# Expert weights by pairs of rows instead of runs of eight, in a two-block transformer kernel on one Trainium2 core

## The chip, the cores and the metric

The kernel runs as one program on one core of a Trainium2 chip. The metric is the device time of one execution in microseconds (us); the median of three runs of the kernel before is 2499.73 us (2496.23 to 2500.72). All data is fp32; some matmuls use the fp32r form on operands split into a high and a low part.

## The reference

Two blocks follow one another on 256 tokens of width 1024. The first block (two layers of feed-forward, convolution, pooling and differential attention) is not touched by the change. The second block has two layers; each ends with a hierarchical mixture of experts. Of 32 experts a token takes two of the eight in its best group. The part that matters:

```
def hier_moe(xf, w_rg, b_rg, w_re, b_re, w1, w3, w2):
    ...
    def expert_block(args):
        xblk, e = args
        return (jax.nn.silu(xblk @ w1[e]) * (xblk @ w3[e])) @ w2[e]
    yb = lax.map(expert_block, (xb, block_exp)).reshape(R, D)
    out = jnp.zeros((T + 1, D), yb.dtype).at[row_tok].add(yb * row_gate[:, None].astype(yb.dtype))
```

w1 and w3 are 1024 x 512 per expert, w2 is 512 x 1024; that is 6 MB per expert and 201 MB per layer, each byte of which is used once. Layer 0 routes 512 rows (256 tokens and 256 context rows), layer 1 routes 256.

## The kernel before

The text of the kernel is one program per engine, joined by semaphores; the order on each engine is written out by hand. SyncE (SP) issues the weight loads, TensorE (PE) the products, ScalarE (ACT) and VectorE (DVE) bring results out of PSUM, GpSimd (POOL) gathers token rows.

Expert stage `moe(m)`, once per layer. Every one of the 32 experts gets one block of 64 token slots. Each block has six loads of 1 MB: w1 and w3 in two halves each (`part(wt, e, h)`, lines 612 to 614 and its callers), w2 in two halves. The loads go to a ring of 12 slots (`expert_raw`), in the tiles `raw`, `expert_ahead` and `work`; two pairs go to `expert_once`. The first twelve and more are issued while the stage before still runs. After that `block_loads` issues a load as soon as PE has released the slot that it overwrites: `expert_load` waits for `expert_done`, which PE raises by one per panel used. All loads go through SP's one queue in the order of use.

A matmul contracts over the 128 partitions, so each half of w1 gives four pieces of weights of 128 x 512 (`up_half`, kk = 4h + j). Which rows of w1 stand in which partition is free, as long as the token rows are turned in the same order. Before the change partition p holds rows 8p to 8p+7, so one partition's share of a half is four rows, one run of 8 KB in memory, and every second run of 8 KB belongs to the other half. w2 is held the same way with four rows per partition, two of them (8 KB) in each half.

The token rows are turned in these places, each of which picks every eighth element of a row (every fourth for w2):

- `first_rows` (line 1168): the rows of experts 0 and 1 are not gathered but made by a product of all token rows (`hrow`, as the stationary operand) with one-hots, 8 times `nt` matmuls of 128 x 128 by 128 columns. `nt` is 4 in layer 0 and 2 in layer 1. It runs once per layer, ahead of the first expert.
- `turn` (line 1190): 8 transposes of the 64 gathered rows `xg` per expert.
- `turn_gu` (line 1207): 4 transposes of the 128 x 512 result of the up products `gusb` per expert, for w2.
- The extra blocks (line 1317 on), for experts with more than 64 rows.

The order on PE per expert (`block_of`): up products of b (L1197, L1199), the turn of b+1, down products of b-1 (L1215), the spreading of b-2 into token rows (L1268), turn_gu of b. Ahead of the loop stand norm_T (line 753), the router, the first one-hots on DVE (L2561, L2563) and first_rows; then ACT copies the turned rows (L1840), and the up products of expert 0 begin, with `slot_table` (L1180) between their halves. `xT` is filled from PSUM by copies that are the same for each order.

The diff touches the views `part`, `first_load`, `once_load` and `extra_loads` on SP's side and the turns on PE's side. Each half of w1, as it stands:

```
w1, w3 = (A[n][m].rearrange("e (p k) n -> p e (k n)", k=KD) for n in ("w1_2", "w3_2"))
return wt[:, bass.ds(e, 1), h * 2048:(h + 1) * 2048]
```

Of the kernel before, what the change touches and what calls it, by code (L numbers as in the profile page):

```python
# [30 lines left out]
P = 128  # L31
D = 1024
KD = D // P
# [26 lines left out]
POOL_WINDOWS = (2, 4, 8, 16)  # L60
TILES = (4, 2)
BLK = 64
EXTRA = (16, 8)
BLOCKS = tuple(EXPERTS + e for e in EXTRA)
HEADS2 = 16
# [55 lines left out]
def build(nc, A, out):  # L121
# [10 lines left out]
    with ExitStack() as ctx:  # L132
# [46 lines left out]
        ps = ctx.enter_context(nc.psum_tensor("ps", [P, 8, BANK], F32))  # L179
# [9 lines left out]
        ident, tri, iota = k("ident"), k("tri"), k("iota")  # L189

        hrow = w(R0, 4096).rearrange("p (t d) -> p t d", t=4)
# [109 lines left out]

        less_sinks = rt[:, 0:HEADS2]


        xg = w(R0, 2048).rearrange("p (b n) -> p b n", b=2)
        xT = w(R3 + 5120, 1024).rearrange("p (b n) -> p b n", b=2)
        first_onehot = w(R1, 512).rearrange("p (t b n) -> p t b n", t=4, b=2)
        gusb = w(R0 + 3072, 1024).rearrange("p (b n) -> p b n", b=2)
# [202 lines left out]
        def expert_raw(m, x):  # L511

            if x < RAW:
                return raw[:, (SPLIT_PANELS[m] + x) % RAW, :]
            if x < RAW + 2 * SPLIT:
                return ahead[:, x - RAW, :]
            return w(R3 + (x - RAW - 2 * SPLIT) * KD * PC, KD * PC)

        def once_raw(i):

            return once[:, i // 2, i % 2 * KD * PC:(i % 2 + 1) * KD * PC]

        def extra_raw(m, x):

            return expert_raw(m, x if x < RAW else x + 2 * SPLIT)
# [41 lines left out]
        def _(sp):  # L567
# [55 lines left out]
                ffn(2 * l + 1, A["ffn2_w_gate"][l], A["ffn2_w_up"][l], A["ffn2_w_down"][l])  # L623

            def moe(m):
                w1, w3 = (A[n][m].rearrange("e (p k) n -> p e (k n)", k=KD) for n in ("w1_2", "w3_2"))
                w2 = A["w2_2"][m].rearrange("e (p c) n -> p e (c n)", c=4)

                def part(wt, e, h):

                    return wt[:, bass.ds(e, 1), h * 2048:(h + 1) * 2048]

                def expert_load(y, back, x, src):

                    sp.wait_ge(expert_done, MAIN * m + y - back + 1)
                    first_load(x, src)

                def first_load(x, src):
                    sp.dma_start(expert_raw(m, x).rearrange("p (a n) -> p a n", a=1), src).then_inc(expert_landed[x], 16)

                def once_load(i, src):
                    sp.dma_start(once_raw(i).rearrange("p (a n) -> p a n", a=1), src).then_inc(once_landed, 16)

                def up_part(e, j):
                    return part((w1, w3)[j % 2], e, j // 2)

                def block_loads(e, like, back):
                    for j in range(4):
                        expert_load(up_panel(e, j), back, up_slot(like, j), up_part(e, j))
                    for h in range(2):  # L650
                        expert_load(down_panel(e - 1, h), back, down_slot(like - 1, h), part(w2, e - 1, h))

                def raw_load(j):
                    sp.wait_ge(w_ready, SPLIT_PANELS[m] + j - RAW + 1)
                    first_load(j, up_part(0, j))

                def ahead_pair(p):

                    for x in (4 + p % SPLIT, 4 + SPLIT + p % SPLIT):
                        first_load(x, up_part(1, x - 4) if x < 8 else part(w2, 0, x - 8))  # L660

                def last_up_loads():
                    for j in range(2):
                        first_load(up_slot(2, j), up_part(2, j))

                def once_pair(i):

                    once_load(i, up_part(2, i + 2))
                    once_load(2 + i, part(w2, 1, i))

                po = (G0["even_out"], G0["odd_out"])[m]
                if m == 1:
                    sp.wait_ge(panel_done, G0["odd"] + 6)
                    once_pair(1)
                for j in range(3):
                    raw_load(j)
                if m == 1:
                    sp.wait_ge(o_ready, 16 + 16)
                    last_up_loads()
                sp.wait_ge(panel_done, po + 2)  # L680
                ahead_pair(po + 1)
                raw_load(3)
                sp.wait_ge(panel_done, po + 3)
                ahead_pair(po + 2)
                sp.wait_ge(panel_done, po + 4)
                ahead_pair(po + 3)
                sp.wait_ge(logit_ready, 2 * m + 1)
                once_pair(0)
                if m == 0:
                    once_pair(1)  # L690
                    sp.wait_ge(rows_ready, TILES[0])
                    last_up_loads()
                block_loads(3, 3, 16)
                block_loads(4, 4, 16)
                with sp.Fori(2, EXPERTS // 2 - 1) as i:
                    for v in (1, 2):
                        block_loads(2 * i + v, 4 + v, RING)
                block_loads(EXPERTS - 1, EXPERTS - 1, RING)
                for h in range(2):
                    expert_load(down_panel(EXPERTS - 1, h), RING, down_slot(EXPERTS - 1, h), part(w2, EXPERTS - 1, h))  # L700

                def extra_loads(e):

                    for j in range(4):
                        sp.dma_start(extra_raw(m, j).rearrange("p (a n) -> p a n", a=1),
                                     part((w1, w3)[j % 2], e, j // 2)).then_inc(ex_landed[m], 16)
                    for h in range(2):
                        sp.dma_start(extra_raw(m, 4 + h).rearrange("p (a n) -> p a n", a=1),
                                     part(w2, e, h)).then_inc(ex_landed[m], 16)

                sp.wait_ge(extra_ready, m + 1)
                used = sp.value_load(extra_used[0:1, m:m + 1], min_val=0, max_val=EXTRA[m])
                with sp.If(used > 0):
                    sp.wait_ge(expert_done, MAIN * (m + 1) - 2)
                    extra_loads(sp.value_load(extra_id[0:1, 0:1], min_val=0, max_val=EXPERTS - 1))
                    with sp.Fori(1, EXTRA[m]) as i:
                        e = sp.value_load(extra_id[0:1, bass.ds(i, 1)], min_val=0, max_val=EXPERTS - 1)
                        sp.wait_ge(ex_pe[m], PE_STEPS[m] * i - (PE_STEPS[m] - 4))
                        extra_loads(e)
                    sp.wait_ge(ex_pe[m], PE_STEPS[m] * EXTRA[m])  # L720
                    sp.drain()
                with sp.Else():
                    sp.drain()
# [12 lines left out]
        def _(pe):  # L736
# [399 lines left out]
            def moe(m):  # L1136
# [25 lines left out]
                def first_rows():  # L1162

                    pe.wait_ge(first_ready, m + 1)
                    pe.wait_ge(rows_ready, TILES[0] * m + nt)
                    for kk in range(KD):
                        for t in range(nt):
                            mm = pe.matmul(ps[:, 3 * (kk // 4), kk % 4 * P:(kk % 4 + 1) * P],  # L1168
                                           hrow[:, t, :].rearrange("s (p k) -> s k p", k=KD)[:, kk, :],
                                           first_onehot[:, t, :, :].rearrange("p b n -> p (b n)"),  # L1170
                                           start=t == 0, stop=t == nt - 1)
                        if kk % 4 == 3:
                            mm.then_inc(xgt_ready, 1)
# [11 lines left out]

                def turn(par):

                    rows = xg[0:BLK, par, :].rearrange("s (p k) -> s k p", k=KD)
                    for kk in range(KD):
                        mm = pe.transpose(ps[:, 0, kk * BLK:(kk + 1) * BLK], rows[:, kk, :], ident[0:BLK, 0:BLK])  # L1190
                    return mm

                def up_half(par, h, w1, w3):
# [8 lines left out]

                def turn_gu(par):

                    rows = gusb[:, par, :].rearrange("s (p c) -> s c p", c=4)
                    for c in range(4):
                        mm = pe.transpose(ps[:, 2, c * P:(c + 1) * P], rows[:, c, :], ident)  # L1207
                    return mm

                def down_half(par, h, w2):  # L1210
# [99 lines left out]
                with pe.If(used > 0):  # L1310
# [3 lines left out]
                        pe.wait_ge(sum_added, 2 * (EXPERTS - 2))  # L1314
                    with pe.Fori(0, EXTRA[m]) as i:
                        pe.wait_ge(ex_gathered[m], 16 * i + 16)
                        rows = xg[0:BLK, 0, :].rearrange("s (p k) -> s k p", k=KD)
                        for kk in range(KD):
                            mm = pe.matmul(ps[:, 0, kk * BLK:(kk + 1) * BLK], rows[:, kk, :], ident[0:BLK, 0:BLK],
                                           start=True, stop=True)  # L1320
                        mm.then_inc(ex_pe[m], 1)
                        pe.wait_ge(ex_landed[m], 96 * i + 96)
# [1709 lines left out]
```

## Time and profile before

| | |
|---|---|
| median of three runs | 2499.73 us (2496.23 to 2500.72) |
| the profiled execution, its own time | 2497.31 us |
| its span, first to last instruction | 2495.5 us |
| PE busy, weight loads busy | 93%, 65% |
| DVE, ACT, POOL busy | 51%, 28%, 4% |
| mean granted TensorE clock | 0.972 of full |
| moved by the DMA queues | 673.23 MB, 270 GB/s |
| expert stages | about 1290 to 1815 us and 1970 to 2495 us |

The time of an execution is its span and 1.8 us around it. A slice of the page's 40 is 62.4 us wide. In all windows below, the DMA share is the mean busy share of the core's 16 DMA engines; packets that overlap a little are counted in full, so a queue that never rests shows 1.01 or 1.02.

### The profile page before, as it was taken

How to read it: one execution, taken by the hardware profiler on the slowest of the kernel's cores; microseconds unless marked ns; L12 is line 12 of the kernel's file. 1: busy time of each engine (PE TensorE's matmuls, PEld its weight loads, DVE VectorE, ACT ScalarE, POOL GpSimd, SP SyncE). 2: the span in 40 equal slices, each digit the busy share in tenths (PEclk: the TensorE clock that was granted, in tenths of full speed). 3: DMA queues.
4: the chain of work that ended last, by engine and by line, in shares of the span. 5: the costliest groups of instructions: out<-in, count | busy, mean ns of one | idle time of the engine just before them, and what ended most of it. 6: DMA issues, size and time to landing. Idle time of an engine off the chain costs nothing.

```text
span 2495.5 us, 37267 instructions
## 1 busy us (share of the span) xinstructions
PE 2314.0 (93%) x14806; PEld 1624.4 (65%) x14806; DVE 1281.4 (51%) x2038; ACT 689.8 (28%) x945; POOL 110.7 (4%) x203
## 2 busy tenths in 40 slices
PE   8999999989999989999969999999988789988988
PEld 7888798879888788888765444333375644333333
DVE  5556655555556655572464566555578532111112
ACT  4334543343334543352221110000046411100100
POOL 1000100000000000000000000000000000000000
PEclk9999999999999999999989999999999989999999
DMA  9774538756765367742367999999932479999997
GB/s 327 254 250 147 154 110 272 244 186 226 260 224 160 96 234 270 255 148 88 91 227 288 407 404 411 409 409 409 388 116 85 184 277 410 413 408 410 415 417 307
DMA packets 237088, 673.23 MB, mean 270 GB/s; under 512 B 25709, under 2 KB 165245, under 8 KB 183584
## 3 DMA queue, kind: packets, MB, share of 16 engines
q1 hardware_dynamic: 213584, 642.82, 69.0%
q0 software_dynamic: 8208, 13.46, 1.9%
q10 hardware_dynamic: 15168, 15.16, 1.9%
q8 instruction: 91, 1.49, 0.2%
q14 instruction: 37, 0.30, 0.0%
HBM read 674.57 MB, written 4.29 MB: 272 GB/s over the span
## 4 chain that ended last, share of the span: by engine, by line
PE 68%; DMA 19%; DVE 7%; DVEq 2%; ACT 2%; issue 1%; ACTq 1%; SPq 0%
DMA raw<-in_w 19%; PE ps L739 14%; PE ps L740 14%; PE ps L741 14%; PE ps L1197 10%; PE ps L1215 4%; PE ps L753 2%; PE ps L1268 2%; PE ps L780 2%; DVE w_lo L1969 1%; PE ps L1190 1%; PE ps L1168 1%; PE ps L1207 1%; PE ps L1409 1%; PE ps L1417 1%
## 5 line engine op out<-in xcount | busy, mean ns | idle before, releaser
L1969 DVE TENSOR_TENSOR w_lo<-raw,w_hi 128x2048 fp32r<-128x2048 f32 x180 | 411.1, 2289 | 329.1 <-ACT w_hi L1459 328.6
L739 PE MATMUL ps<-t_hi,w_hi 128*128 128x256 f32 (+1 forms) x1568 | 455.9, 291 | 4.5 <-DVE w_lo L1969 4.4
L1459 ACT CAST w_hi<-raw 128x2048 fp32r<-128x2048 f32 x180 | 342.0, 1905 | 409.4 <-PE ps L741 394.3
L740 PE MATMUL ps<-t_lo,w_hi 128*128 128x256 f32 (+1 forms) x1568 | 453.9, 289 | 0.0
L741 PE MATMUL ps<-t_hi,w_lo 128*128 128x256 f32 (+1 forms) x1568 | 451.0, 288 | 0.0
L739 PE MATMUL ps<-w_hi,t_hi 128*128 128x256 f32 (+1 forms) x1088 | 350.4, 322 | 9.9 <-DVE t_lo L1969 7.7
L741 PE MATMUL ps<-w_hi,t_lo 128*128 128x256 f32 (+1 forms) x1088 | 349.6, 321 | 0.0
L740 PE MATMUL ps<-w_lo,t_hi 128*128 128x256 f32 (+1 forms) x1088 | 349.6, 321 | 0.0
L739 PEld LDWEIGHTS ps<-t_hi,w_hi 128*128 128x128 f32 x1568 | 296.4, 189 | 24.6 <-issue 13.4
L2683 DVE SCALAR_TENSOR_TENSOR work<-ps,work 128x512 f32<-128x512 f32 x64 | 48.0, 751 | 499.2 <-PE ps L1215 499.2
L741 PEld LDWEIGHTS ps<-t_hi,w_lo 128*128 128x128 f32 x1568 | 297.3, 190 | 4.6
L740 PEld LDWEIGHTS ps<-t_lo,w_hi 128*128 128x128 f32 x1568 | 295.9, 189 | 5.6
L1197 PE MATMUL ps<-raw,work 128*64 128x512 f32 x512 | 233.7, 601 | 22.9 <-DMA raw<-in_w 21.3
L1197 PE MATMUL ps<-expert_ahead,work 128*64 128x512 f32 x480 | 222.1, 608 | 23.6 <-DMA expert_ahead<-in_w 23.2
L1199 PE MATMUL ps<-raw,work 128*64 128x512 f32 x512 | 234.2, 602 | 0.0
L739 PEld LDWEIGHTS ps<-w_hi,t_hi 128*128 128x128 f32 x1088 | 209.6, 193 | 27.6 <-DVE t_lo L1969 8.8
L1199 PE MATMUL ps<-expert_ahead,work 128*64 128x512 f32 x480 | 222.6, 609 | 0.0
L741 PEld LDWEIGHTS ps<-w_hi,t_lo 128*128 128x128 f32 x1088 | 208.1, 191 | 14.1
L740 PEld LDWEIGHTS ps<-w_lo,t_hi 128*128 128x128 f32 x1088 | 207.8, 191 | 13.4
L1820 ACT COPY work<-ps 128x512 f32<-128x512 f32 x64 | 37.5, 586 | 524.8 <-PE ps L1199 524.8
L2697 DVE TENSOR_TENSOR x_rows<-x_rows,ps 128x1024 f32<-128x1024 f32 x126 | 147.8, 1215 | 41.2 <-PE ps L1268 41.2
L1197 PEld LDWEIGHTS ps<-raw,work 128*64 128x64 f32 x512 | 65.6, 137 | 152.1 <-issue 146.6
(352 smaller groups left out, 2594.2 us busy)
## 6 DMA issues: line engine op xcount, KB each, us to landing
expert_ahead<-in_w SPq DMA_DIRECT2D x188, 1024.0 KB, 24.2
raw<-in_w SPq DMA_DIRECT2D x128, 1024.0 KB, 23.4
work<-in_w SPq DMA_DIRECT2D x60, 1024.0 KB, 25.6
work<-in_w_mod SPq DMA_DIRECT2D x32, 1536.0 KB, 6.6
raw<-in_ffn_w_gate SPq DMA_DIRECT2D x44, 1024.0 KB, 9.0
raw<-in_ffn_w_up SPq DMA_DIRECT2D x44, 1024.0 KB, 10.1
raw<-in_ffn_w_down SPq DMA_DIRECT2D x44, 1024.0 KB, 4.9
raw<-in_w_in SPq DMA_DIRECT2D x18, 1024.0 KB, 5.3
```

The source lines that it names most:

```text
L739: pe.matmul(dst, a[0], b[0], start=start, stop=False)
L740: pe.matmul(dst, a[0], b[1], start=False, stop=False)
L741: return pe.matmul(dst, a[1], b[0], start=False, stop=stop)
L753: mm = pe.matmul(ps[:, norm_bank(n, s) + j, q * P:(q + 1) * P], norm_source(n)[:, t, kk * P:(kk + 1) * P], diag(n)[:, t, :], start=True, s ...
L780: mm = pe.matmul(ps[32 * q:32 * q + 32, bank + a // BANK, 0:n], cond[:, kk, :], mod_raw[:, q * MOD_Q + a:q * MOD_Q + a + n], start=True, s ...
L1197: first = pe.matmul(ps[0:BLK, 1, :], xT[:, par, kk * BLK:(kk + 1) * BLK], w1[:, j * BANK:(j + 1) * BANK], start=kk == 0, stop=kk == KD - 1)
L1199: mm = pe.matmul(ps[BLK:P, 1, :], xT[:, par, kk * BLK:(kk + 1) * BLK], w3[:, j * BANK:(j + 1) * BANK], start=kk == 0, stop=kk == KD - 1)
L1215: mm = pe.matmul(ps[BLK * half:BLK * half + BLK, 3, :], am[:, par, c * BLK:(c + 1) * BLK], w2[:, j * D + half * BANK:j * D + (half + 1) * ...
L1268: mm = pe.matmul(ps[:, bank + 2 * (t % 2) + half, :], token_onehot[h, slot, t, :], y_parts[h, slot, part, :], start=start and part == 0, s ...
L1459: act.copy(slot(j)[0], src).then_inc(w_hi_ready, 1)
L1969: return dve.tensor_tensor(dst, src, hi.bitcast(F32), ALU.subtract)
L2697: return dve.tensor_tensor(xres[:, t, :], xres[:, t, :], psf[:, at:at + D], ALU.add)
```

## The change

`RUN = 2` is new. Partition p of a half of w1 or w3 now holds, of each 256 rows, rows 2p and 2p+1. A half is 512 rows in a block of 1 MB without holes, in two blocks of 256 rows (q), and one partition's share of each is one run of two rows, 4 KB. Of w2 a half is 256 rows without holes, of which partition p holds rows 2p and 2p+1, one run of 8 KB. The turns follow: a chunk of 128 elements of a token row is picked with a step of two. The destination of every load keeps its place and its size; only the view with which it is written has one more dimension. The number of loads, of matmuls, of waits and their order are the same.

```diff
+RUN = 2
...
+        def row_chunk(rows, kk):
+
+            return rows.rearrange("s (q p j) -> s q j p", q=KD // RUN, j=RUN)[:, kk // RUN, kk % RUN, :]
...
-                w1, w3 = (A[n][m].rearrange("e (p k) n -> p e (k n)", k=KD) for n in ("w1_2", "w3_2"))
-                w2 = A["w2_2"][m].rearrange("e (p c) n -> p e (c n)", c=4)
+                w1, w3 = (A[n][m].rearrange("e (h q p j) n -> p e h q (j n)", h=2, q=4 // RUN, j=RUN) for n in ("w1_2", "w3_2"))
+                w2 = A["w2_2"][m].rearrange("e (h p j) n -> p e h (j n)", h=2, j=2).unsqueeze(3)
...
-                    return wt[:, bass.ds(e, 1), h * 2048:(h + 1) * 2048]
+                    return wt[:, bass.ds(e, 1), h, :, :]
+
+                def panel_at(dst, src):
+
+                    return dst.rearrange("p (a q n) -> p a q n", a=1, q=src.shape[2])
...
-                    sp.dma_start(expert_raw(m, x).rearrange("p (a n) -> p a n", a=1), src).then_inc(expert_landed[x], 16)
+                    sp.dma_start(panel_at(expert_raw(m, x), src), src).then_inc(expert_landed[x], 16)
...
-                                           hrow[:, t, :].rearrange("s (p k) -> s k p", k=KD)[:, kk, :],
+                                           row_chunk(hrow[:, t, :], kk),
...
-                    rows = xg[0:BLK, par, :].rearrange("s (p k) -> s k p", k=KD)
                     for kk in range(KD):
-                        mm = pe.transpose(ps[:, 0, kk * BLK:(kk + 1) * BLK], rows[:, kk, :], ident[0:BLK, 0:BLK])
+                        mm = pe.transpose(ps[:, 0, kk * BLK:(kk + 1) * BLK], row_chunk(xg[0:BLK, par, :], kk), ident[0:BLK, 0:BLK])
...
-                    rows = gusb[:, par, :].rearrange("s (p c) -> s c p", c=4)
+                    rows = gusb[:, par, :].rearrange("s (h p j) -> s h j p", h=2, j=2)
                     for c in range(4):
-                        mm = pe.transpose(ps[:, 2, c * P:(c + 1) * P], rows[:, c, :], ident)
+                        mm = pe.transpose(ps[:, 2, c * P:(c + 1) * P], rows[:, c // 2, c % 2, :], ident)
```

## Rows read from the trace of the kernel before

**Rows 1.** The page: weight loads' busy tenths and GB/s of 40 slices.
```profile
PEld 7888798879888788888765444333375644333333
...
GB/s 327 254 250 147 154 110 272 244 186 226 260 224 160 96 234 270 255 148 88 91 227 288 407 404 411 409 409 409 388 116 85 184 277 410 413 408 410 415 417 307
```

**Rows 2.** The page: the gathers' queue; DMA issues with count, KB each, us to landing.
```profile
q0 software_dynamic: 8208, 13.46, 1.9%
...
expert_ahead<-in_w SPq DMA_DIRECT2D x188, 1024.0 KB, 24.2
...
raw<-in_ffn_w_up SPq DMA_DIRECT2D x44, 1024.0 KB, 10.1
```

**Rows 3.** Windows of PE: stretch, length, busy (count), granted clock, DMA share, GB/s.
```profile
1370.00:1796.00 426.00, 413.22 (x2128) 1.00 1.01 409
2057.00:2477.00 420.00, 387.73 (x1908) 0.98 1.01 411
...
1300.00:1315.00 15.00, 8.64 (x34) 0.62 1.01 424
...
1370.00:1575.00 205.00, 205.00 (x1060) 1.00 1.01 407
```

**Rows 4.** PE's waits in 1370 to 1796, then 2057 to 2477: us, times, longest.
```profile
PE ps L1197 <- DMA expert_ahead<-in_w: 6.4, 8, 1.5
PE ps L1197 <- DMA raw<-in_w: 5.8, 6, 1.3
...
PE ps L1197 <- DMA expert_ahead<-in_w: 16.8, 11, 2.1
PE ps L1197 <- DMA raw<-in_w: 15.5, 11, 2.9
```

**Rows 5.** Timeline at the first expert of layer 0: start, us, engine, line, what.
```profile
1307.95 15.54 PE L1168 MATMUL ps<-work 128*128 128x128 f32 x64 [4.06 <-DVEq L2563]
...
1314.93 1.80 DVE L2609 TENSOR_SCALAR work<-consts,work 128x48 f32<-128x48 f32 x8
...
1324.22 0.64 PE L1197 MATMUL ps<-raw,work 128*64 128x512 f32 x1 [0.73 <-ACT work L1840]
...
1327.89 5.17 SPq L639 DMA_DIRECT2D raw<-in_w  x4
```

**Rows 6.** DMA of 1974 to 1984 and 895 to 900; windows as in rows 3.
```profile
DMA packets 583, 4.27 MB, mean 427 GB/s; under 512 B 63, under 2 KB 63, under 8 KB 63
...
DMA packets 561, 2.10 MB, mean 420 GB/s; under 512 B 48, under 2 KB 48, under 8 KB 561
...
639.00:643.00 4.00, 4.00 (x22) 1.00 1.04 367
895.00:897.00 2.00, 2.00 (x20) 1.00 1.01 414
```

**Rows 7.** Windows of PE, columns as in rows 3: L753, then L1168 three times.
```profile
1284.77:1289.30 4.53, 4.53 (x43) 1.00 0.00 0
1307.90:1311.40 3.50, 3.45 (x14) 0.50 1.04 430
1311.50:1323.40 11.90, 11.90 (x51) 1.00 0.32 136
2005.20:2013.30 8.10, 7.92 (x32) 0.63 0.01 3
```

**Rows 8.** Timeline of PE, columns as in rows 5: contiguous weights, then turns.
```profile
1280.51 9.11 PE L753 MATMUL ps<-work 128*128 128x128 f32 x64 [6.75 <-DVE work L2034]
...
1986.26 5.93 PE L753 MATMUL ps<-work 128*128 128x128 f32 x32 [5.49 <-DVE work L2034]
...
1934.29 1.09 PE L1409 MATMUL ps<-consts,work 128*128 128x128 f32 x8
...
1428.10 1.09 PE L1190 MATMUL ps<-consts,work 64*128 64x64 f32 x8
...
1707.36 0.75 PE L1207 MATMUL ps<-consts,work 128*128 128x128 f32 x4
```

More of the change, by code:

```diff
@@ L638, in first_load @@
                 def first_load(x, src):
-                    sp.dma_start(expert_raw(m, x).rearrange("p (a n) -> p a n", a=1), src).then_inc(expert_landed[x], 16)
+                    sp.dma_start(panel_at(expert_raw(m, x), src), src).then_inc(expert_landed[x], 16)
                 def once_load(i, src):
-                    sp.dma_start(once_raw(i).rearrange("p (a n) -> p a n", a=1), src).then_inc(once_landed, 16)
+                    sp.dma_start(panel_at(once_raw(i), src), src).then_inc(once_landed, 16)
                 def up_part(e, j):
@@ L704, in extra_loads @@
                     for j in range(4):
-                        sp.dma_start(extra_raw(m, j).rearrange("p (a n) -> p a n", a=1),
-                                     part((w1, w3)[j % 2], e, j // 2)).then_inc(ex_landed[m], 16)
+                        src = part((w1, w3)[j % 2], e, j // 2)
+                        sp.dma_start(panel_at(extra_raw(m, j), src), src).then_inc(ex_landed[m], 16)
                     for h in range(2):
-                        sp.dma_start(extra_raw(m, 4 + h).rearrange("p (a n) -> p a n", a=1),
-                                     part(w2, e, h)).then_inc(ex_landed[m], 16)
+                        src = part(w2, e, h)
+                        sp.dma_start(panel_at(extra_raw(m, 4 + h), src), src).then_inc(ex_landed[m], 16)
                 sp.wait_ge(extra_ready, m + 1)
@@ L1316, in moe @@
                         pe.wait_ge(ex_gathered[m], 16 * i + 16)
-                        rows = xg[0:BLK, 0, :].rearrange("s (p k) -> s k p", k=KD)
                         for kk in range(KD):
-                            mm = pe.matmul(ps[:, 0, kk * BLK:(kk + 1) * BLK], rows[:, kk, :], ident[0:BLK, 0:BLK],
+                            mm = pe.matmul(ps[:, 0, kk * BLK:(kk + 1) * BLK], row_chunk(xg[0:BLK, 0, :], kk), ident[0:BLK, 0:BLK],
                                            start=True, stop=True)
```

## The prediction, as put on record before the result was known

> **What bounds the kernel now.** I read the page first: TensorE is busy 93% of the span, but the 40 slices show two plateaus at 404 to 417 GB/s, with the load digit of TensorE falling from 7 or 8 to 3 or 4 [rows 1]. These are the two expert stages, and the expert loads (384 of 1 MB in four tiles; the largest group stands in the rows, 188) take about 24 us from issue to landing, against 10 us for w_up of a feed-forward stage [rows 2]. So next the windows over them: from 1370 to 1796 us and from 2057 to 2477 us the queues are busy all the time (share 1.01) at 409 and 411 GB/s [rows 3]. In the first part of the first stretch TensorE has no gap (205 of 205 us), because it eats loads that were made ahead; the DMA runs at the same rate then, 407 GB/s [rows 3]. Later the waits of TensorE are for weights to land and for nothing else [rows 4]. Each stretch therefore ends when the bytes are through, and TensorE's work inside it can shrink without moving the end; its waits for DMA in the two stretches are 12.2 and 32.3 us [rows 4], which would only grow. What moves the end is the rate of the loads, and the moment at which the stream starts. It starts with the first panel that the first expert releases: SP issues at 1327.89 [rows 5]. Ahead of that stands a serial chain: first_rows on TensorE (line 1168), 15.54 us, then ScalarE's copies (L1840, PE waits 0.73 us for the first), then the first expert product at 1324.22 [rows 5]. The second stage has the same chain with 32 matmuls in 7.92 us [rows 7].
>
> **The change, part one: 4 KB pieces for w1 and w3.** 256 of 384 loads now come as 256 packets of 4 KB instead of 128 of 8 KB; w2 keeps 8 KB. Price of a packet: in 1974 to 1984 us all data packets are expert weights of 8 KB (520 packets above 8 KB, 4.27 MB), and 427 GB/s move with the queues full. In 895 to 900 us all data packets are 4 KB (513, 2.10 MB, a ScalarE queue alone): 420 GB/s, and 414 in the 2 us from 895. Where 1 KB pieces run, 367 GB/s [rows 6]. Per engine and packet that is 8192*16/427 = 307.0 ns, 4096*16/420 = 156.0 ns, 1024*16/367 = 44.6 ns: some 5 to 7 ns of each packet don't depend on its size. So a pair of 4 KB packets takes 312 ns where one of 8 KB took 307.
>
> The bytes of the two full stretches are 426*0.409 + 420*0.411 = 346.9 MB [rows 3]. The gathers on q0 move at most 13.46 MB in 60 calls [rows 2], 0.22 MB beside the 6.29 MB of an expert, so 3.4% of it; 335 MB are weights and two thirds, 223.4 MB, are w1 and w3. At 427 GB/s they take 523.2 us, at 420 GB/s 531.9 us: **+8.7 us**. Bounds: 0 if the new order reads as fast as the old one, and +16.4 us at the 414 GB/s of the two-microsecond window (539.6 us) [rows 6]. I take the five-microsecond row, since it averages over the gaps between loads. Below zero: no row shows it; the old pieces at 427 GB/s run above every 4 KB row, though 409 in the loaded stretch leaves 4% that something else (the gathers, or the order of the addresses) takes. I count from 1370 and 2057 us on, since ahead of these the ring runs full now and then and a slower load is absorbed.
>
> The Trainium skill, "DMA: Bandwidth & Descriptors", section "Why small descriptors are slow (HBM only)", gives each packet a fixed overhead of about 3 cycles on the DMA's internal bus; at that page's 850 MHz it is 3.5 ns for each added packet, by which the sum would be about 27,300 added packets per 16 engines, 1,700 each, 6 us. The rows of the trace, which decide, give 5 ns and 8.7 us; no run here shows the mechanism itself.
>
> SP issues the same number of DMAs. A DMA of 1 KB pieces (1024 of them) is no rarer on this queue in the feed-forward stages, and in the full stretches SP issues six per expert (6.29 MB at 409 GB/s, 15.4 us), so its issue time is hidden behind a backlog of 24 us [rows 2].
>
> **Part two: first_rows with a step of two.** 64 fp32 matmuls, each with 128 x 128 weights read at a step of eight elements. They cost 15.54 us, and their price does not follow the clock: 14 in 3.45 us at a granted clock of 0.50 and 51 in 11.90 us at 1.00, 246 and 233 ns each [rows 7]. The same shape and type with contiguous weights (line 753) at clock 1.00: 43 in 4.53 us, 105 ns [rows 7]. So the reading of the weights sets the pace, not the array, and at full clock it costs over twice a contiguous read. If a step of two (two elements of every four) reads as a contiguous one, I can take whole groups: 64 matmuls of L753, half-clock start included, last 9.11 us [rows 8], 15.54 - 9.11 = 6.4 us less. For the second stage 32 of L753 last 5.93 us against 7.92 [rows 7, 8]; but L1168 starts there at half clock and the clock rises late (0.63 over the whole of it [rows 7]), so I take 1.6 rather than 2.0. Together **-8.0 us**. Bounds: 0 (step two as dear as step eight) and -8.4 (6.4 + 2.0).
>
> The Trainium skill, "SBUF — State Buffer", section "Door 1: The DMA port swizzle", says SBUF is read in lines of 16 bytes and that two accesses in a row must hit a line for full speed; fp32 at a step of eight (32 B) hits each line once, at a step of two (8 B) twice. By that rule the whole 8 us come; rows 7 agree for steps one and eight, and none shows a step of two.
>
> Does the gain reach the end? After first_rows nothing else is late: VectorE's one-hots for the slot table are through at 1314.93 + 1.80 = 1316.73 us [rows 5], and TensorE would reach slot_table at about 1317.1 (end of first_rows) + 0.7 (to L1197) + 3.5 (half of the first expert's products) = 1321.3. The weights of expert 0 are there: PE's wait at 1324.22 is for ScalarE [rows 5], and the queues that were full until 1315 [rows 3] belong to panels used later. Table, gathers, release of the first panel and SP's stream all follow by the same step, so the full stretch begins 6.4 us earlier.
>
> **Part three: the turns in the loop.** turn is 8 transposes of 64 rows at a step of eight, 1.09 us at clock 1.00; 8 contiguous ones of 128 rows (L1409) take 1.09 us too; turn_gu (4 at a step of four) 0.75 us [rows 8]. Nothing to gain on turn, at most 0.2 us of 4 on turn_gu, and 63 of 64 lie in stretches that the loads end: 0. The last turn_gu, behind the last load, at most 0.2 us. A step that lost would be hidden by the same 44 us of waits [rows 4]. The path for extra experts runs no products in this trace.
>
> **Sum.** +8.7 - 8.0 = +0.7 us. The profiled execution took 2497.31 us (span 2495.5 and 1.8 around it), so 2498.0 by its own time; it lies 2.4 us under the median of the runs, so 2500.4, which I write as 2501. A measurement of this kernel can tell about 0.2%, 5 us, from no change.
>
> **Rivals.**
> A, slower: the 4 KB pieces are the dearer end. With 414 GB/s for them, +16.4 - 8.0 = +8.4 us, 2508. It decides from the point at which the loads cost over 13 us, 223.4/(523.2 + 13) = 416.6 GB/s, half way between my two rows. For it: the 414 row, the 1 KB row, and that each expert now puts 80 packets instead of 48 on an engine, which gathers can cut in between. Against: 420 over the longer row.
> B, slower: a step of two is as dear as eight (the trace has no row). Then first_rows stays at 15.54 and 7.92 us and only +8.7 is left: 2508. Against it: turn at a step of eight shows no loss in rows 8, so a step is not dear by itself.
> C, faster: the new loads are contiguous blocks in memory (w1 and w3 in two blocks of 512 KB, w2 in one of 1 MB) where the old left out every second 8 KB, and this makes up for the added packets: 0 - 8.0, 2491.7. For: 409 against 427 GB/s is not explained by any row. Against: the clean 427 were reached with the old pattern, so it costs little there.
> D: the order of rows changes nothing in the work at all, neither reads nor first_rows: 2499.7, which is inside my forecast's band and has no chance of its own.
>
> **From cases to numbers.** The forecast (the two parts cancel within 5 us) 0.46; A 0.23; B 0.10; C 0.21. The likeliest case alone spans 2495 to 2505. The range goes from C's time to just under A's far end with 4 us of B and A combined (+16.4 and no gain would be 2516): 2491 to 2512, which leaves out about 2 in 10. Faster by over 0.2% is C, 0.21; slower is A and B, 0.33; the same 0.46.
>
> **What the changed profile would show.** Packets under 8 KB rise by 65,536 and the total by 32,768. L1168 in 9 and 6 us instead of 15.54 and 7.92, with its weight loads near 190 ns at full clock. SP's first expert issue after first_rows at 1321.5. The rate of the full stretches at 404 to 406 instead of 409 to 411 GB/s and TensorE's waits for expert weights up from 44 us by about 9 plus what the earlier start gives. Turns at 1.09 us as before. I am wrong if the rate holds at 409 or more (C), if it falls under 402 (A), or if L1168 keeps 240 ns (B).

## The result, and the profile after

Measured side by side, 16 runs each: 2498.27 us before (2495.28 to 2502.75), 2503.92 us after (2500.64 to 2505.92). The ratio is 1.0021, 95% interval 1.0014 to 1.0029, which is 3.5 to 7.2 us slower. The profiled execution of the changed kernel is the fastest of its 16: 2500.64 us, span 2498.8, so the two profiled executions differ by 3.3 us and not by 5.65, the difference of the medians.

The page of the changed kernel: packets by size, queues, the chain of waits by line, and the issues of the expert loads (count, KB each, us to landing).

```profile
DMA packets 269856, 673.23 MB, mean 269 GB/s; under 512 B 25709, under 2 KB 165245, under 8 KB 249120
...
PE ps L748 14%; PE ps L749 14%; PE ps L750 14%; PE ps L1205 10%; DMA expert_ahead<-in_w 7%; PE ps L1223 5%; SPq L648 5%; DMA raw<-in_w 5%; PE ps L762 2%; PE ps L1276 2%; PE ps L789 2%; PE ps L1198 2%; DVE w_lo L1976 1%; PE ps L1215 1%; PE ps L1177 1%
...
expert_ahead<-in_w SPq DMA_DIRECT2D x188, 1024.0 KB, 20.2
```

The bytes are the same, the packets 32,768 more, and those under 8 KB 65,536 more (183,584 before, from the same line of the page). SP's own queue work appears in the chain with 5%.

Windows of TensorE over the two full stretches, which answer to [rows 3], and its waits in them (first stretch, then second), which answer to [rows 4]:

```profile
1370.00:1796.00 426.00, 409.71 (x2098) 1.00 1.02 402
2057.00:2477.00 420.00, 385.40 (x1876) 0.98 1.02 406
```

```profile
PE ps L1205 <- DMA raw<-in_w: 8.2, 8, 1.5
PE ps L1205 <- DMA expert_ahead<-in_w: 7.1, 8, 1.9
...
PE ps L1205 <- DMA raw<-in_w: 21.3, 11, 3.0
PE ps L1205 <- DMA expert_ahead<-in_w: 13.3, 9, 2.2
```

402 and 406 GB/s stand where 409 and 411 stood, and the waits for weights grew from 44.5 to 49.9 us. Now the timeline around first_rows, which answers to [rows 5]: layer 0, then (last two lines) layer 1. L1177 is first_rows, L2616 the one-hots, L1205 the first expert product.

```profile
1305.50 9.43 PE L1177 MATMUL ps<-work 128*128 128x128 f32 x64 [4.07 <-DVEq L2570]
1312.49 1.80 DVE L2616 TENSOR_SCALAR work<-consts,work 128x48 f32<-128x48 f32 x8
...
1315.66 0.64 PE L1205 MATMUL ps<-raw,work 128*64 128x512 f32 x1 [0.74 <-ACT work L1847]
...
1319.34 5.25 SPq L648 DMA_DIRECT2D raw<-in_w  x4
...
2003.55 6.41 PE L1177 MATMUL ps<-work 128*128 128x128 f32 x32 [1.51 <-DVEq L2570]
2010.70 0.64 PE L1205 MATMUL ps<-raw,work 128*64 128x512 f32 x1 [0.74 <-ACT work L1847]
```

first_rows takes 9.43 instead of 15.54 us, and 6.41 instead of 7.92. To see the whole, take each stage from the start of the first to the start of the last up product (L1197 before, L1205 after), and first_rows from the start of its first to that of its last matmul. Times in us, all from the traces:

| kernel | first_rows, layer 0 / 1 | stage, layer 0 / 1 |
|---|---|---|
| before | 15.13 / 7.51 | 470.58 / 462.11 |
| after | 9.15 / 6.14 | 476.62 / 468.66 |
| e1, 4 KB pieces alone | 15.14 / 7.52 | 479.51 / 469.59 |
| e2, RUN = 4 | 14.80 / 7.34 | 472.74 / 461.57 |
| e3, RUN = 1 | 8.87 / 6.33 | 497.88 / 483.38 |
| e4, experts 0 and 1 by pairs | 9.37 / 6.10 | 469.22 / 462.09 |
| e6, gathers to both halves | 15.14 / 7.52 | 469.61 / 464.02 |
| e7, e4 and e6 together | 9.17 / 6.30 | 471.32 / 463.68 |

So the stages lose 6.04 + 6.55 = 12.6 us and first_rows gives 5.98 + 1.37 = 7.4 us back: 5.2 us, beside the measured 5.65. Each row of the table is one execution: the five kernels whose loads stay at 8 KB (before, e2, e4, e6, e7) already differ by 3.5 us in layer 0 and 2.5 us in layer 1, so the 12.6 is good to a few us. The rates say the same: 426 us at 409 GB/s take 433.4 us at 402, and 420 at 411 take 425.2 at 406, again 12.6 us in all. The profiled pair differ by less, because first_rows began at 1305.50 in the one and at 1307.95 us in the other. The instructions of TensorE ahead of it are the same in all kernels here, and in the eight traces of whole kernels that start lies between 1305.5 and 1310.3 us, without an order by kernel, so I do not put it down to the change.

### The profile page after: what moved, and what is told of

Read it like the earlier page. It is cut to its first block, busy times and chain, and to the rows that moved or that the text cites. A ratio compares the mean times of both kernels' runs of the same rounds, so it can differ in the third digit from the quotient of the medians.

```text
span 2498.8 us, 37267 instructions
## 1 busy us (share of the span) xinstructions
PE 2311.6 (93%) x14806; PEld 1624.6 (65%) x14806; DVE 1281.3 (51%) x2038; ACT 689.4 (28%) x945; POOL 110.4 (4%) x203
## 4 chain that ended last, share of the span: by engine, by line
PE 70%; DMA 12%; DVE 6%; SPq 5%; ACT 2%; DVEq 2%; issue 1%; ACTq 1%
PE ps L748 14%; PE ps L749 14%; PE ps L750 14%; PE ps L1205 10%; DMA expert_ahead<-in_w 7%; PE ps L1223 5%; SPq L648 5%; DMA raw<-in_w 5%; PE ps L762 2%; PE ps L1276 2%; PE ps L789 2%; PE ps L1198 2%; DVE w_lo L1976 1%; PE ps L1215 1%; PE ps L1177 1%
## 5 line engine op out<-in xcount | busy, mean ns | idle before, releaser
L1205 PE MATMUL ps<-raw,work 128*64 128x512 f32 x512 | 238.1, 610 | 30.9 <-DMA raw<-in_w 29.5
L1207 PE MATMUL ps<-raw,work 128*64 128x512 f32 x512 | 239.2, 612 | 0.0
L1205 PE MATMUL ps<-expert_ahead,work 128*64 128x512 f32 x480 | 218.4, 600 | 21.4 <-DMA expert_ahead<-in_w 20.4
L1207 PE MATMUL ps<-expert_ahead,work 128*64 128x512 f32 x480 | 219.1, 602 | 0.0
L1205 PEld LDWEIGHTS ps<-raw,work 128*64 128x64 f32 x512 | 66.7, 140 | 160.8 <-issue 155.5
## 6 DMA issues: line engine op xcount, KB each, us to landing
expert_ahead<-in_w SPq DMA_DIRECT2D x188, 1024.0 KB, 20.2
```

The source lines that it names most:

```text
L1205: first = pe.matmul(ps[0:BLK, 1, :], xT[:, par, kk * BLK:(kk + 1) * BLK], w1[:, j * BANK:(j + 1) * BANK], start=kk == 0, stop=kk == KD - 1)
L1207: mm = pe.matmul(ps[BLK:P, 1, :], xT[:, par, kk * BLK:(kk + 1) * BLK], w3[:, j * BANK:(j + 1) * BANK], start=kk == 0, stop=kk == KD - 1)
```

## The experiments

All but e5 are whole kernels, timed beside the kernel before on the same chip.

**e1, the 4 KB pieces alone.** Partition p keeps its eight rows; which of them belong to which half is exchanged, so that the pieces are 4 KB and the step of the turns stays eight.

```diff
-                w1, w3 = (A[n][m].rearrange("e (p k) n -> p e (k n)", k=KD) for n in ("w1_2", "w3_2"))
+                w1, w3 = (A[n][m].rearrange("e (p a h k) n -> p e h a (k n)", a=2, h=2, k=2) for n in ("w1_2", "w3_2"))
...
-                        kk = 4 * h + j
+                        kk = 4 * (j // 2) + 2 * h + j % 2
```

> The 4 KB pieces alone: partition p keeps rows 8p to 8p+7, but half 0 of w1 and w3 takes rows 0, 1, 4, 5 of them and half 1 rows 2, 3, 6, 7, so each load has 256 pieces of 4 KB that leave every second 4 KB out; the turns and first_rows keep their step of eight. Theory (each added packet costs its engine some 4 to 5 ns, whatever the addresses): the two expert stages, from the first to the last L1197-type product, last about 476 and 468 us as in the changed kernel, against 470.6 and 462.1 before; first_rows stays at 15.5 and 7.9 us; the time is the kernel before plus 12 us, ratio 1.005. Rival (the order of the addresses made the loads slow, not the number of packets): stages within 1 us of the kernel before, ratio 1.000.

Measured: 2514.03 us against 2498.15, ratio 1.0064 (1.0051 to 1.0077), 13 to 19 us slower and 15.9 by the medians, where 12 were expected. The stages are 8.9 and 7.5 us longer than before, the rates are those of the changed kernel:

```profile
1400.00:1780.00 380.00, 361.37 (x1852) 1.00 1.02 401
2150.00:2450.00 300.00, 268.25 (x1288) 0.97 1.02 406
```

The columns are those of [rows 3]. This is the loss of the change without its gain, and with the turns at their old step: the loss is not TensorE's. The rival, that the addresses did it, falls: here every second 4 KB is left out, in the change nothing is, and both lose. e1 loses 16.4 us in the stages and the change 12.6; that difference is not explained, and may be of single executions: the profiled run of e1 is the slowest of its five, that of the change the fastest of its 16. By the medians it is 15.9 against 5.65 + 7.4 = 13.0 us, with overlapping intervals (13 to 19 and 11 to 15).

**e2, pieces of 8 KB without gaps.** The changed kernel with one number edited.

```diff
-RUN = 2
+RUN = 4
```

> The changed kernel with RUN = 4: pieces of 8 KB again, each load still one block of 1 MB without holes, and a step of four in the turns and in first_rows. Theory (packets): stages 470 and 462 us again; if a step of four (16 B) reads weights as slowly as a step of eight, first_rows is 15.3 and 7.8 us and the ratio to the kernel before is 1.000; if it reads at full speed, the ratio is 0.997. Rival (addresses without holes cost the time): stages 476 and 468 us, ratio 1.005. A third: without holes 8 KB pieces are faster than before, stages under 468 and 460, ratio under 0.998.

Measured: 2499.19 us against 2498.15, ratio 1.0003 (0.9994 to 1.0011). With 8 KB pieces the rates are back at those of before (409 and 413 GB/s in these windows):

```profile
1400.00:1780.00 380.00, 367.91 (x1887) 1.00 1.01 408
2150.00:2450.00 300.00, 273.25 (x1324) 0.98 1.01 413
```

and with a step of four first_rows is slow again (timeline of TensorE):

```profile
1307.80 15.20 PE L1177 MATMUL ps<-work 128*128 128x128 f32 x64 [4.06 <-DVEq L2570]
```

So both effects of the change are gone at once; e1 and e4, which part them, say that the loss goes with the size of the piece and the gain with the step. Loading without gaps brought nothing by itself: the third answer falls too.

**e3, pieces of 2 KB.**

```diff
-RUN = 2
+RUN = 1
```

> The changed kernel with RUN = 1: pieces of 2 KB for w1 and w3, contiguous chunks in the turns. Theory (packets): 96 packets more per engine and expert than before where the changed kernel has 32 more, so 3 times 12.6 = 38 us longer stages (483 to 490 and 475 to 482 us), first_rows 9.1 and 6.1 us or a little less, together 30 us over the kernel before, ratio 1.012. Rival (the loss is a fixed one of the new order, or of SP's issuing): no further loss over the changed kernel, ratio 1.002.

Measured: 2535.49 us against 2498.15, ratio 1.0154 (1.0139 to 1.0169), 35 to 42 us slower. The stages are 27.3 and 21.3 us longer than before, 48.6 together, where three times 12.6 is 38. A loss that grows with the number of pieces while SP issues as many loads as before is not a fixed one: the rival falls. The direction is that of the theory and the size is over a quarter above it, most of it in stage 0 (27.3 against 18.1 us); why is not settled. The windows show 384 and 392 GB/s:

```profile
1400.00:1780.00 380.00, 339.80 (x1752) 0.98 1.04 384
2150.00:2450.00 300.00, 250.26 (x1242) 0.98 1.04 392
```

In layer 0 first_rows with contiguous weights takes 9.15 us (8.87 from first to last start), beside 9.43 at a step of two: the step of two costs next to nothing.

**e4, the gain alone.** Only experts 0 and 1, whose token rows first_rows makes and whose loads are made ahead, come by pairs of rows.

```diff
+                early_w = [A[n][m].rearrange("e (h q p j) n -> p e h q (j n)", h=2, q=2, j=2) for n in ("w1_2", "w3_2")]
...
                 def up_part(e, j):
+                    if isinstance(e, int) and e < 2:
+                        return early_w[j % 2][:, e:e + 1, j // 2, :, :]
                     return part((w1, w3)[j % 2], e, j // 2)
...
-                                           hrow[:, t, :].rearrange("s (p k) -> s k p", k=KD)[:, kk, :],
+                                           hrow[:, t, :].rearrange("s (q p j) -> s q j p", q=4, j=2)[:, kk // 2, kk % 2, :],
```

> The gain of first_rows alone: w1 and w3 of experts 0 and 1 of each layer (8 loads, made ahead of the stage) come by pairs of rows as in the changed kernel and first_rows turns with a step of two; all other experts are loaded and turned as before, with pieces of 8 KB. Theory: first_rows 9.4 and 6.4 us instead of 15.5 and 7.9, stages 470.6 and 462.1 us as before, so 7.4 us less than the kernel before, 2491 us, ratio 0.997. Rival (the earlier start of the loads is given back, since the queues are the bound or something else comes late): stages longer by what first_rows gains, ratio 1.000.

Measured: 2490.48 us against 2498.15, ratio 0.9974 (0.9965 to 0.9982), 4.5 to 8.7 us faster and 7.7 by the medians, where 7.4 were expected. In the traces of TensorE first_rows lasts

```profile
1309.05 9.65 PE L1173 MATMUL ps<-work 128*128 128x128 f32 x64 [4.06 <-DVEq L2568]
```

and 6.38 us in layer 1, and the stages are 1.4 and 0.0 us shorter than before. The earlier start isn't given back: it moves the whole load stream. This version beats the kernel before and the changed one, by 0.3 and 0.5%.

**e5, the price of a packet by itself.** A kernel of loads alone, executed once. Its forms and SP's loop:

```
FORMS = ("8 KB with gaps", "8 KB", "4 KB pairs", "4 KB with gaps", "2 KB")
...
                for i in range(LOADS):
                    x = i % SLOTS
                    if uses[x]:
                        sp.wait_ge(landed[x], 16 * uses[x])
                    e, c = divmod(i, 4)
                    src = view(f, A[("w1_2", "w3_2")[c % 2]], e + 12 * g, c // 2)
                    sp.dma_start(slots[:, x, :].rearrange("p (a q n) -> p a q n", a=1, q=src.shape[2]), src).then_inc(landed[x], 16)
```

> Only loads: the kernel leaves out all of the computation and stores x as its output. SP streams 48 expert panels of 1 MB per stretch through 12 slots (a slot is loaded again when its last load has landed), in ten stretches: five forms of piece (8 KB with every second 8 KB left out, as before; 8 KB without gaps; pairs of rows, 4 KB, as in the change; 4 KB with every second 4 KB left out; 2 KB), first without and then with GpSimd loads of 64 rows of 4 KB beside them, one for each six panels, as the gathers come in the expert stages. Theory 1 (a packet has a fixed price that the clean windows of the kernel before showed too low): already without the row loads, each added packet costs an engine about 7 ns: 427 GB/s for 8 KB, 414 to 417 for 4 KB, 390 to 395 for 2 KB. Theory 2 (the clean price is 5 ns and the gathers, which cut in between packets, add the rest): without them 427, 420 and 407 GB/s, and with them the 4 KB forms lose more than the 8 KB forms do. Address gaps: both theories expect the forms with and without gaps within 1 GB/s; if gaps cost, they are lower.

Windows of 90 us inside each stretch (SP named, so no busy column; then clock, DMA share, GB/s). The first five are the forms in the order above, alone; the next five the same with the row loads beside them, whose own 15 GB/s are in the sum.

```profile
16.20:106.20 90.00, 1.00 1.01 422
140.20:230.20 90.00, 1.00 1.01 422
262.40:352.40 90.00, 1.00 1.03 409
387.60:477.60 90.00, 1.00 1.03 410
513.40:603.40 90.00, 1.00 1.05 387
647.20:737.20 90.00, 1.00 1.01 397
782.80:872.80 90.00, 1.00 1.01 398
919.10:1009.10 90.00, 1.00 1.03 392
1056.30:1146.30 90.00, 1.00 1.03 393
1193.00:1283.00 90.00, 1.00 1.05 374
```

Per engine and packet that is 8192*16/422 = 310.6 ns, 4096*16/409.5 = 160.0, 2048*16/387 = 84.7. Two of 4 KB cost 9.4 ns more than one of 8 KB, four of 2 KB cost 28.2 ns more, again 9.4 for each added packet. The DMA share of 1.03 and 1.05 in these rows says that the 16 engines never rested: the packets themselves take longer, and the engines do not wait for SP. Theory 1 holds in kind, and its price was still too low (7 ns); theory 2 falls, and the other way round: beside the row loads the step from 8 to 4 KB costs 5 GB/s instead of 12.5. These are plain loads of 64 rows, not the gathers by index of the whole kernel. With and without gaps agree within 1 GB/s.

**e6, gathers to both halves of the partitions.**

```diff
-                    return pool.indirect_dma_start(out=xg[0:BLK, par, :], out_offset=None, in_=h_dram,
+                    return pool.indirect_dma_start(out=xg[BLK * par:BLK * par + BLK, par, :], out_offset=None, in_=h_dram,
...
-                    rows = xg[0:BLK, par, :].rearrange("s (p k) -> s k p", k=KD)
+                    half = slice(BLK * par, BLK * par + BLK)
+                    rows = xg[half, par, :].rearrange("s (p k) -> s k p", k=KD)
...
-                        mm = pe.transpose(ps[:, 0, kk * BLK:(kk + 1) * BLK], rows[:, kk, :], ident[0:BLK, 0:BLK])
+                        mm = pe.transpose(ps[:, 0, kk * BLK:(kk + 1) * BLK], rows[:, kk, :], ident[half, half])
```

> The kernel before, with one edit: the gathered rows of odd experts go to partitions 64 to 127 instead of 0 to 63 (their turn reads them there). Loads, pieces and steps are as before. It asks where the difference between 421.8 GB/s (8 KB pieces alone) and the 409 and 413 GB/s of the expert stages goes. Theory (the 64 partitions of a gather belong to half of the 16 DMA engines, whose weight packets then come late, and each panel waits for its slowest engine): some 30 gathered rows per expert in stage 0 and 15 in stage 1 are 0.6 and 0.3 us more for eight engines; shared by all they cost half: stage 0 shorter by about 8 us, stage 1 by about 4, ratio 0.995. Rival (the gathers slow all engines alike, by memory or by the switch between queues): stages as before, ratio 1.000.

Measured: 2500.78 us against 2498.55, ratio 1.0012 (1.0003 to 1.0021). No gain; the stages are 1.0 us shorter and 1.9 us longer. The gain that the theory of the uneven share forecast does not come; which engine moved a packet no trace here shows. Why the stages reach 409 and 411 GB/s where the same loads alone reach 422 is not settled, but e5 points at the gathers: beside row loads of 15 GB/s the sum fell from 422 to 397. In the two full stretches the gathers' queue moved 3.34 and 1.78 MB, 8 and 4 GB/s; in proportion that gives 409 and 415 GB/s, an estimate from these rows; the windows from 1400 and 2150 us of the kernel before show 409 and 413. No whole kernel ran without its gathers.

**e7, e4 and e6 together.**

> The kernel of e4 (experts 0 and 1 by pairs of rows, first_rows with a step of two, all else with 8 KB pieces) and the edit of e6 together. Theory: the gains add, since one moves the start of the load stream and the other its rate: 7.7 us and what e6 brings, near 2479 us if that is 12 us. Rival: the faster stream is given back because TensorE (14.7 and 13.4 us for an expert when nothing is late) becomes the bound in stage 0, whose loads then take 15.3 us: not expected, but it would show as waits of SP for TensorE and a gain under the sum.

Measured: 2493.10 us against 2498.55, ratio 0.9978 (0.9969 to 0.9987), no better than e4 alone, as e6 has nothing to add.

## Why the prediction was right, and where its sizes were not

The predicted time was 2501 us with 2491 to 2512 around it; 2503.92 were measured. The forecast that the two parts cancel within 0.2% was just missed or just met: the ratio is 1.0021, with an interval from 0.14 to 0.29%.

**What bounds the kernel: right.** The stages follow the rate of the loads in all eight whole kernels, and what first_rows gained in e4 (5.8 + 1.4 us) came through whole (7.7 us by the medians, 4.5 to 8.7 by the interval).

**Part one, +8.7 us: right in kind, too small.** The stages lost 12.6 us, and e1, which isolates this part, 15.9 in time (13 to 19). The mis-sized term is the price of an added packet, 5 ns. It was worked out from 427 and 420 GB/s in windows of 10 and 5 us of [rows 6]; in windows of 90 us the same two sizes move 422 and 409.5 GB/s (e5). Shortness alone does not explain it. Cut into pieces of 10 us (8 KB) and 5 us (4 KB), the stretches of e5 without row loads reach at most

```profile
140.20:150.20 10.00, 1.00 1.02 426
312.40:317.40 5.00, 1.00 1.03 413
```

427 lies at the upper edge, 420 outside. The window from 895 us was of another kind. It moves loads that ScalarE issued from 890 to 893 us, and only `x_rows<-in_ctx` among them reads different rows; the others write one row of 4 KB to all 128 partitions (`partition_broadcast` at their callers):

```profile
890.40 0.36 ACTq L1446 DMA_DIRECT2D work<-in_post_norm  x1
890.80 0.45 ACTq L1446 DMA_DIRECT2D x_rows<-in_ctx  x1
891.28 0.49 ACTq L1446 DMA_DIRECT2D work<-in_norm_mix_g  x1
891.79 1.35 ACTq L1446 DMA_DIRECT2D work<-mod_rows  x2
```

That the repeated row made it faster is likely and not shown. The longer windows give 223.4/0.4095 - 223.4/0.422 = 16.2 us for the 223.4 MB of the sum, as e1 measured. Beside row loads, with their 15 GB/s taken off, 223.4/0.3775 - 223.4/0.3825 = 7.7 us. The changed kernel's stages, whose gathers move 8 and 4 GB/s, lie between. The two-microsecond row that I put down as the dear end, 414 GB/s, was nearer than the one that I took. Nearly all that was measured beyond the forecast of +0.7 us is this term. Rival A, the dearer packets, turned on 13 us: 12.6 by the traces, 13.0 by the medians and 15.9 in e1 stand on both sides of that line, and the measured +5.65 us lies midway between the forecast and A's +8.4, so A was about as near the truth as the forecast.

**Part two, -8.0 us: right.** -7.4 measured by starts. A step of two reads the weights nearly like contiguous ones: the median distance between the starts of two matmuls of first_rows in layer 0 is 118 ns at a step of two, 112 contiguous (e3), 233 at four (e2), 238 at eight. In layer 1, where the granted clock is at half for most of it (mean 0.58 over first_rows of the changed kernel), step two and contiguous are both at 213 ns and eight at 240, so there was less to gain (1.4 us). Rival B falls. This is what the Trainium skill, "SBUF — State Buffer", section "Door 1: The DMA port swizzle", says of lines of 16 bytes that must be hit twice; the 233 ns at a step of four, which is one hit per line, bear it out more sharply than the step of eight could. The same passage of the Trainium skill, "SBUF — State Buffer", section "Door 1: The DMA port swizzle", gives 4 fp32 as the distance that costs nothing; the 233 ns at a step of four speak against that.

**Part three, 0: right in the sum, wrong in the reading.** turn got slower by 0.08 us. Timeline of TensorE in the changed kernel, which answers to [rows 8], and in e3:

```profile
1419.95 1.17 PE L1198 MATMUL ps<-consts,work 64*128 64x64 f32 x8
```

```profile
1431.45 0.71 PE L1198 MATMUL ps<-consts,work 64*128 64x64 f32 x8
```

I had taken 1.09 us for a turn without loss, since contiguous transposes took 1.09 as well [rows 8]. Those have 128 moving columns and these 64; of the same shape, contiguous, a turn takes 0.71 us. So the step did cost a third of a turn, and two costs as much as eight there. That the sum stayed right in spite of this reading is luck. turn runs 60 times (480 transposes; first_rows makes the rows of experts 0 and 1), so the change adds some 5 us to TensorE's work in the stages. That the loads hide it is argued from queues that never rest; the nearest test is e2, with 8 KB pieces and the same slow turn:

```profile
1428.67 1.17 PE L1198 MATMUL ps<-consts,work 64*128 64x64 f32 x8
```

Its stages are 2.2 us longer and 0.5 shorter than before, within what the kernels with 8 KB pieces differ by, so up to some 2 us in layer 0 are not excluded.

**Rival C, the gapless order makes up for the packets: fell** (e2 and e5). **The signs to look for:** the packet counts are exact; SP's first issue came at 1319.34 instead of 1321.5, near the 2.45 us by which first_rows began earlier in this execution; the rates are 402 and 406 where I said 404 to 406, the first at the edge that I had named for rival A; the waits for weights grew by 5.4 and not by 9 us or more. They do not size the loss: in e1, whose turns are as before, they grew by 7.8 us (from 44.5 to 52.3) for 16.4 us in the stages. That gathers cut in between weight packets, which I held for a reason why the loss could grow, does not make it larger in e5, where row loads stand for them: there it gets smaller.

## What to carry to other kernels

When the loads set the pace, halving the pieces from 8 to 4 KB costs 3% of their rate even if the address range becomes contiguous, and what TensorE gains inside that stretch is worth nothing (e3's turns took 60 times 0.38 = 23 us less, and its stages still grew by 48.6 us); a gain counts only in the serial part that starts the stream. Ask then whether the few transfers that feed the serial part can have the other layout alone: that took the whole gain at no cost (e4). And read the price of a packet from a stretch of tens of microseconds with the same kind of load, or from a kernel that does nothing else.

## What the runs showed of the hardware that was not expected

- The price of an added packet is the same, 9.4 ns, from 8 to 4 KB and from 4 to 2 KB, alone on the queue (e5). The Trainium skill, "DMA: Bandwidth & Descriptors", section "Why small descriptors are slow (HBM only)", has about 3 cycles, which by an estimate at that page's 850 MHz is 3.5 ns; the runs show over twice that.
- A full queue shows as long issues on SP. The instructions of SP's queue in the kernel before and in the changed one (min/median/max ns):

```profile
L639 SPq DMA_DIRECT2D expert_ahead<-in_w x188: 327/333/2467, 1250.9 to 2457.2; - x188
```

```profile
L648 SPq DMA_DIRECT2D expert_ahead<-in_w x188: 340/978/8087, 1248.3 to 2465.5; - x188
```

  With more packets per load an issue takes 0.98 instead of 0.33 us in the median and up to 8 us, and the time from issue to landing falls from 24.2 to 20.2 us. SP stands in the chain of waits with 5% instead of 0%. In e5 an issue takes 2.1 us in the median with 8 KB pieces already, at 422 GB/s, so a long issue by itself does not slow the stream. It reads like a queue that is full: in the stretch from 1370 to 1796 us SP's waits for TensorE to release a slot fell from 282 to 146 us while its issues grew longer, and in e5 too the shortest issue is 0.33 us.
